# 31-tap depthwise convolution by four shifted copies in 32-column groups, and another order of the stages

**Profile.** How to read it: one execution, slowest core, us unless ns; L and a number is a source line. 1 busy time by engine, 2 the same in 40 slices (tenths; PEclk the granted TensorE clock), 3 DMA queues, 4 the chain that set the end, 5 groups by cost and what they waited for, 6 DMA issues and landing times.

```text
span 3576.9 us, 56683 instructions; the slowest of 8 cores (3520.0 to 3576.9 us)
## 1 busy us (share of the span) xinstructions
PE 3095.3 (87%) x16536; PEld 1537.2 (43%) x16536; DVE 2041.6 (57%) x3591; ACT 1699.1 (48%) x3320; POOL 1500.0 (42%) x1301
## 2 busy tenths in 40 slices
PE   3677887778827899999999887888989999999997
PEld 2433333333313455555555443444445555555553
DVE  4445565555516456676665464565565556766654
ACT  2444455444425455566555433433355555655553
POOL 1133322334244344555544444444464445554443
PEclk8899999989968999999999998998999999999998
DMA  5012210221139312222221845462391112222211
GB/s 110 25 51 71 68 49 27 71 72 48 48 87 171 65 32 58 64 64 64 64 57 26 139 107 117 96 155 67 106 177 46 30 53 64 64 64 64 64 27 50
DMA packets 172881, 257.80 MB, mean 72 GB/s; under 512 B 14624, under 2 KB 145696, under 8 KB 172576
## 3 DMA queue, kind: packets, MB, share of 16 engines
q1 hardware_dynamic: 124704, 205.10, 20.3%
q0 software_dynamic: 47872, 49.06, 9.8%
HBM read 234.97 MB, written 68.18 MB: 85 GB/s over the span
## 4 chain that ended last, share of the span: by engine, by line
PE 68%; DMA 10%; POOL 6%; issue 6%; DVE 4%; ACT 4%; SPq 1%; another core or an unknown queue 0%; DVEq 0%; POOLq 0%; ACTq 0%
PE ps L1076 33%; PE ps L1057 20%; PE ps L1093 4%; PE ps L360 3%; PE ps L394 3%; DMA xq<-xT 2%; PE ps L373 2%; DMA xrr<-xsB 2%; DMA xf<-xsB 2%; PE ps L280 2%; POOL accm L780 1%; POOL xf L1279 1%; POOL fm L801 1%; DMA xsA<-xf 1%; ACT pb L471 1%
## 5 line engine op out<-in xcount | busy, mean ns | idle before, releaser
L1220 DVE SCALAR_TENSOR_TENSOR y<-ps,smallt,y 128x456 f32<-128x456 f32 (+2 forms) x1584 | 984.2, 682 | 667.4 <-ACT y L1160 667.3
L1076 PE MATMUL ps<-hn,WA 128*128 128x458 bf16 (+2 forms) x6336 | 1249.9, 358 | 15.3 <-DVE y L1220 8.5
L1076 PEld LDWEIGHTS ps<-hn,WA 128*128 128x128 bf16 x6336 | 618.8, 98 | 637.7 <-issue 26.3
L1057 PE MATMUL ps<-actr,WA 128*128 128x456 bf16 (+3 forms) x3744 | 726.1, 356 | 14.7 <-DMA WA<-wdn 14.7
L1160 ACT ACTIVATE y<-ps,smallt 128x456 f32<-128x456 f32 (+2 forms) x792 | 497.9, 639 | 377.7 <-PE ps L1076 373.6
L1294 POOL TENSOR_TENSOR actr<-y 128x456 bf16<-128x456 f32 (+2 forms) x396 | 467.8, 1181 | 458.3 <-ACT y L1138 289.4
L1057 PEld LDWEIGHTS ps<-actr,WA 128*128 128x128 bf16 x3744 | 366.7, 98 | 370.0 <-issue 17.7
L1266 POOL TENSOR_TENSOR acc<-acc,sqr 128x458 f32<-128x458 f32 (+5 forms) x270 | 316.2, 1171 | 325.1 <-ACT sqr L1111 315.6
L1093 PE MATMUL ps<-hn,WA 128*128 128x458 bf16 (+1 forms) x1728 | 357.8, 368 | 2.2 <-DVE actr L1248 2.1
L1279 POOL TENSOR_TENSOR xf<-xf,xrr 128x456 f32<-128x456 f32 (+3 forms) x216 | 246.5, 1146 | 245.9 <-DVE xf L1204 187.6
L1187 ACT ACTIVATE xf<-ps 128x456 f32<-128x456 f32 (+3 forms) x216 | 120.5, 558 | 477.4 <-PE ps L1057 477.4
(11 more groups left out here) (129 smaller groups left out, 2868.8 us busy)
## 6 DMA issues: line engine op xcount, KB each, us to landing
xf<-xsA SPq DMA_DIRECT2D x128, 229.0 KB, 4.8
xrr<-xsA SPq DMA_DIRECT2D x128, 228.0 KB, 4.0
WA<-wup POOLq DMA_DIRECT2D x20, 1024.0 KB, 23.7
xm<-xT SPq DMA_DIRECT2D x64, 256.0 KB, 4.6
xq<-xT SPq DMA_DIRECT2D x64, 256.0 KB, 3.3
xsA<-fm SPq DMA_DIRECT2D x64, 256.0 KB, 2.6
xf<-xsB SPq DMA_DIRECT2D x64, 229.0 KB, 6.1
xsB<-xf SPq DMA_DIRECT2D x64, 228.0 KB, 2.9
```

What stands on the lines that cost most here:

```text
L1057: mm = eng.matmul(b[:, 0:w], lhsT=lhs(k, m), rhs=actr[k][:, 0:w], start=k == 0, stop=k == nk - 1)
L1076: mm = eng.matmul(b[:, 0:n], lhsT=w_up(p, j, half, c), rhs=hn[:, c, 0:n], start=c == 0, stop=c == 7)
L1220: eng.scalar_tensor_tensor(out=y[q % NY][:, 0:w], in0=bank(G, "up", j, half)[:, 1 - tap:n - 1 - tap], scalar=sc(wcol + 1 - tap), in1=y[q % ...
```

**Timings so far.**

| | us |
|---|---|
| time, median of 3 runs | 3566.63 (from 3564.93) |
| the profiled execution: its own time, and its span | 3578.5, 3576.9 |
| TensorE / VectorE / ScalarE / GpSimd busy | 3095.3 / 2041.6 / 1699.1 / 1500.0 |
| convolution matmuls (`ps<-abuf,DG`, 1116 of them) busy, whole mixer | 249.9 |

**Task.**

```python
D_MODEL, SEQ, BATCH, A_CH, A_CONV, D_FF = 1024, 16384, 2, 512, 31, 2816

def conv_attn_mixer(h, ...):                     # layer 0
    a_lin, a_gate, q, k, v = split(h @ w_in)
    a = a_lin * sigmoid(a_gate)                  # 512 channels
    a = causal_dwconv(a, a_conv_w) + a_conv_b    # 31 taps, each channel by itself
    a = silu(layer_norm(a, a_ln_g, a_ln_b))
    q, k = partial_rope(q), partial_rope(k)
    o = sliding_window_attention(q, k, v, sinks) # window 128, 8 q heads, 2 kv heads
    return concatenate([a, o]) @ w_out

def short_conv_mixer(h, w_in, conv_w, w_out):    # layer 1
    b_gate, c_gate, u = split(h @ w_in, 3)
    return (b_gate * causal_dwconv(c_gate * u, conv_w)) @ w_out

def reference(x, ...):
    for i in range(2):
        m = mixer_i(rms_norm(x, mix_norm_pre[i]))
        x = x + rms_norm(m, mix_norm_post[i])
        f = conv_glu_ffn(rms_norm(x, ffn_norm_pre[i]))
        x = x + rms_norm(f, ffn_norm_post[i])
    return x
```

**Modification.** The gated channels `ab` are stored in device memory (`a_d`), and read back four times, shifted by 0, 1, 2 and 3 tokens; partition 32k + p of `xs` holds channel p of a group of 32 at shift k. A chunk's convolution is then 8 x 4 matmuls: each contracts 128 partitions (32 channels at 4 shifts, so four taps; the 32nd tap is zero) and writes 32 partitions, the four groups one after another in program order with `tile_position` 0, 32, 64, 96. The weights `DG` are made by one VectorE instruction. There are two `hm`, and the next h is a step of its own (H), chunk by chunk; C is one step, L, R, N follow in the same round as C, and D and the attention's last block of a tile come in the round after. The layer norm's subtraction is GpSimd's. In the second stage the sum of squares in a short-convolution tile comes in the middle of the output projection, no longer after the seventh of eight groups.

```diff
+    a_d = nc.dram_tensor("a_d", [512, 32 + T], BF16).ap()
...
-        DG = sb("DG", [128, 124 * 128], BF16, m)
-        identh = sb("identh", [128, 128], BF16, m)
+        DG = sb("DG", [128, 128, 32], BF16, m)
...
-        hm = sb("hm", [128, 8, NT], BF16, m)
+        hm = [sb("hm%d" % i, [128, 8, NT], BF16, m) for i in range(2)]
...
-        abuf = [sb("abuf%d" % c, [128, 30 + NT], BF16, m) for c in range(4)]
+        ab = [sb("ab%d" % c, [128, NT], BF16, m) for c in range(4)]
+        xs = [sb("xs%d" % c, [128, 4, 28 + NT], BF16, m) for c in range(4)]
...
-        FULL = (("Q", 0), ("L", 0), ("Q", 1), ("R", 0), ("T", 0), ("G", 0), ("N", 0), ("S", 0, 0), ("T", 1), ("E", 0, 0), ("Q", 2),
-                ("S", 0, 1), ("D", 0), ("E", 0, 1), ("D", 1), ("S", 1, 0), ("D", 2), ("E", 1, 0), ("S", 1, 1), ("D", 3), ("E", 1, 1),
-                ("P", 0, 0), ("D", 4), ("P", 0, 1), ("Q", 3), ("T", 2), ("D", 5), ("V", 0), ("S", 2, 0), ("D", 6), ("E", 2, 0),
-                ("S", 2, 1), ("D", 7), ("E", 2, 1), ("O", 0), ("P", 1, 0), ("G", 1), ("P", 1, 1), ("U", 0), ("T", 3), ("S", 3, 0),
-                ("G", 2), ("E", 3, 0), ("V", 1), ("F", 0), ("F", 1), ("S", 3, 1), ("G", 3), ("E", 3, 1), ("F", 2), ("F", 3), ("O", 1),
-                ("P", 2, 0), ("F", 4), ("F", 5), ("C", 0, 0), ("P", 2, 1), ("X", 0), ("X", 1), ("C", 0, 1), ("F", 6), ("F", 7), ("V", 2),
-                ("P", 3, 0), ("X", 2), ("X", 3), ("C", 1, 0), ("P", 3, 1), ("O", 2), ("X", 4), ("X", 5), ("C", 1, 1), ("V", 3),
-                ("X", 6), ("X", 7), ("C", 2, 0), ("C", 2, 1), ("W", 0), ("O", 3), ("C", 3, 0), ("C", 3, 1))
+        FULL = (("Q", 0), ("X", 0), ("X", 1), ("P", 3, 0), ("G", 0), ("X", 2), ("X", 3), ("P", 3, 1), ("Q", 1), ("T", 0), ("V", 3), ("G", 1),
+                ("X", 4), ("X", 5), ("O", 3), ("T", 1), ("S", 0, 0), ("G", 2), ("X", 6), ("X", 7), ("S", 0, 1), ("E", 0, 0), ("Q", 2),
+                ("E", 0, 1), ("G", 3), ("S", 1, 0), ("W", 0), ("D", 0), ("T", 2), ("H", 0), ("H", 1), ("S", 1, 1), ("E", 1, 0), ("D", 1),
+                ("H", 2), ("H", 3), ("C", 0), ("E", 1, 1), ("P", 0, 0), ("D", 2), ("H", 4), ("H", 5), ("P", 0, 1), ("Q", 3), ("V", 0),
+                ("D", 3), ("H", 6), ("H", 7), ("C", 1), ("S", 2, 0), ("T", 3), ("O", 0), ("D", 4), ("S", 2, 1), ("E", 2, 0), ("C", 2),
+                ("P", 1, 0), ("E", 2, 1), ("D", 5), ("P", 1, 1), ("C", 3), ("S", 3, 0), ("V", 1), ("D", 6), ("E", 3, 0), ("S", 3, 1),
+                ("D", 7), ("O", 1), ("E", 3, 1), ("P", 2, 0), ("L", 0), ("P", 2, 1), ("U", 0), ("R", 0), ("V", 2), ("F", 0), ("F", 1), ("N", 0),
+                ("O", 2), ("F", 2), ("F", 3), ("F", 4), ("F", 5), ("F", 6), ("F", 7))
...
+                j = i - 1 if st[0] in "DUF" or st[0] in "PVO" and st[1] == 3 else i
...
-        def mpe_c(eng, i, c, part):
+        def mpe_c(eng, i, c):
+
             q, n = 4 * i + c, mt[i][1]
-            if part == 0:
-                bk = y_get(eng, "C", q)
-                eng.wait_ge(s_a, q + 1)
-                if q == 0:
-                    eng.wait_ge(s_diag, 124)
-            bk = yb("C", q)
-            for j in range(16) if part == 0 else range(16, 31):
-                col = (c * 31 + j) * 128
-                mm = eng.matmul(bk[:, 0:n], lhsT=DG[:, col:col + 128], rhs=abuf[c][:, j:j + n], start=j == 0, stop=j == 30)
-            if part == 1:
-                mm.then_inc(s_c, 1)
+            bk = y_get(eng, "C", q)
+            if q == 0:
+                eng.wait_ge(s_diag, 1)
+            eng.wait_ge(s_xs[c], 64 * (i + 1))
+            for k in range(8):
+                for g in range(4):
+                    mm = eng.matmul(bk[32 * g:32 * g + 32, 0:n], lhsT=DG[:, (4 * c + g) * 8 + k, :], rhs=xs[c][:, g, 28 - 4 * k:28 - 4 * k + n],
+                                    start=k == 0, stop=k == 7, tile_position=(0, 32 * g), skip_group_check=True)
...
-        def mdve_h(eng, i):
+        def mdve_h(eng, i, c):
             n = mt[i][1]
             eng.wait_ge(s_mrs, mpre_no(i) + 1)
-            if i > 0:
-                eng.wait_ge(s_glu, 4 * i)
-            for c in range(8):
-                eng.scalar_tensor_tensor(out=hm[:, c, 0:n], in0=xm[:, c, 0:n], scalar=sc(SC_GAIN + c), in1=rsx[:, 0:n],
-                                         op0=ALU.mult, op1=ALU.mult).then_inc(s_h, 1)
+            if i > 1:
+                eng.wait_ge(s_glu, 4 * (i - 1))
+            eng.scalar_tensor_tensor(out=hm[i % 2][:, c, 0:n], in0=xm[:, c, 0:n], scalar=sc(SC_GAIN + c), in1=rsx[:, 0:n],
+                                     op0=ALU.mult, op1=ALU.mult).then_inc(s_h, 1)
...
             if i > 0:
-                w = mt[i - 1][1]
-                eng.wait_ge(s_c, q - 3)
-                eng.tensor_copy(out=abuf[c][:, 0:30], in_=abuf[c][:, w:w + 30]).then_inc(s_car, 1)
-                eng.wait_ge(s_car, q - 3)
-            elif c == 0:
-                eng.wait_ge(s_zero, 6)
-            eng.wait_ge(s_tg, q + 1)
-            eng.scalar_tensor_tensor(out=abuf[c][:, 30:30 + n], in0=tg[:, 0:n], scalar=1.0, in1=yb("G", q, 1)[:, 0:n], op0=ALU.add,
+                eng.wait_ge(s_aw, 16 * (q - 3) + 64)
+            eng.scalar_tensor_tensor(out=ab[c][:, 0:n], in0=tg[:, 0:n], scalar=1.0, in1=yb("G", q, 1)[:, 0:n], op0=ALU.add,
                                      op1=ALU.mult).then_inc(s_a, 1)
...
-                eng.tensor_tensor(out=ac[c][:, 0:n], in0=ac[c][:, 0:n], in1=mean[:, 0:n], op=ALU.subtract).then_inc(s_t1, 1)
...
-                            c = st[1]
-                            eng.wait_ge(s_identh, 2)
-                            for j in range(31):
-                                col = (c * 31 + j) * 128
-                                eng.tensor_scalar(out=DG[:, col:col + 128], in0=identh[:], scalar1=sc(SC_C31 + c * 31 + j), scalar2=None,
-                                                  op0=ALU.mult).then_inc(s_diag, 1)
+                        mdve_g(eng, j, st[1])
+                        if j == 0 and st[1] == 0:
+
+                            eng.wait_ge(s_cst, 16)
+                            eng.scalar_tensor_tensor(out=DG[:], in0=cst[:, 1152:1184].unsqueeze(1).to_broadcast([128, 128, 32]), scalar=0.5,
+                                                     in1=sc(SC_C31, 128).unsqueeze(2).to_broadcast([128, 128, 32]), op0=ALU.mult,
+                                                     op1=ALU.mult).then_inc(s_diag, 1)
...
+        def mpool_n(eng, j):
+            n = mt[j][1]
+            eng.wait_ge(s_mean, j + 1)
+            for c in range(4):
+                eng.tensor_tensor(out=ac[c][:, 0:n], in0=ac[c][:, 0:n], in1=mean[:, 0:n], op=ALU.subtract).then_inc(s_t1, 1)
...
+        def msp_a(eng, i, c):
+
+            (s, n), q = mt[i], 4 * i + c
+            eng.wait_ge(s_a, q + 1)
+            eng.dma_start(out=a_d[c * 128:c * 128 + 128, 32 + s:32 + s + n], in_=ab[c][:, 0:n]).then_inc(s_aw, 16)
+            eng.wait_ge(s_aw, 16 * (q + 1) + 64)
+            if i > 0:
+                eng.wait_ge(s_c, q - 3)
+            for k in range(4):
+                lo = 32 + s - 28 - k
+                eng.dma_start(out=xs[c][32 * k:32 * k + 32, :, 0:28 + n],
+                              in_=a_d[c * 128:c * 128 + 128, lo:lo + 28 + n].rearrange("(g p) t -> p g t", p=32)).then_inc(s_xs[c], 16)
...
+                    if st[0] == "G":
+                        msp_a(eng, j, st[1])
+                    elif st[0] == "H" and j + 2 < NM:
+                        msp_x(eng, j + 2, st[1])
...
-            return 18 if is_mlp(G) else 6
+            return 18
...
-            if G + 1 < NG and j == slot_stat_pre(G):
+            if is_mlp(G) and G + 1 < NG and j == slot_stat_pre(G):
...
-            for m, k0, k1 in order:
+            for at, (m, k0, k1) in enumerate(order):
+                if not is_mlp(G) and at == 2 * early and G + 1 < NG:
+
+                    pe_sum(eng, pre_no(G + 1), tiles[G + 1][2])
...
-    for c in range(4):
-        small[:, SC_C31 + c * 31: SC_C31 + (c + 1) * 31] = c31[:, c * 128:(c + 1) * 128].T
+
+    taps = np.concatenate([c31[::-1], np.zeros((1, 512), f32)], axis=0)
+    small[:, SC_C31:SC_C31 + 128] = taps.reshape(8, 4, 4, 4, 32).transpose(1, 4, 2, 3, 0).reshape(128, 128)
```

More of the change, by code:

```diff
@@ L29 @@
 SC_C31 = 64
-SC_CB = 188
-SC_LNG = 192
-SC_LNB = 196
+SC_CB = 192
+SC_LNG = 196
+SC_LNB = 516
 SC_SINK = 200
@@ L40 @@
 SC_FR = 500
-SC_N = 516
+SC_N = 520
 NT = 512
@@ L57, in build_program @@
     small_d = din("small", [128, SC_N])
-    cst_d = din("cst", [128, 128 + 2 * 512])
+    cst_d = din("cst", [128, 128 + 2 * 512 + 32])
     w1in_d = din("w1in", [D, WIN_EXT])
@@ L89, in build_program @@
         m = es.enter_context(ExitStack())
-        cst = sb("cstt", [128, 128 + 2 * 512], BF16, m)
+        cst = sb("cstt", [128, 128 + 2 * 512 + 32], BF16, m)
         WQ = sb("WQ", [128, 8 * 768], BF16, m)
@@ L106, in build_program @@
         posf = sb("posf", [128, NBLK], F32, m)
-        kid = sb("kid", [128, NBLK * 16], I32, m)
         cosr = sb("cosr", [128, NBLK, 16], F32, m)
```

(159 more changed lines are left out.)

15 lines of the change are left out of this document (7 added, 8 removed).

**After the run.** New time over old: 0.9405, so faster.

The changed kernel takes 3360.36 us (median) beside 3571.52; the ratio is 0.9405, 95% interval 0.9394 to 0.9417, or 212 us less. 3367 us was forecast. The time agrees; its two largest terms do not, and they miss in opposite directions. Of every kernel some executions run with the cores of one half of the chip at a lower clock and take some per cent longer; ratios and traces here are of executions without that.

The account below looks back on a forecast made before the run. TensorE was taken to bound the mixer, up to about 1,050 us. Gains of 135 (convolution) + 10 (weights) + 54 (short convolution) = 199 us took 3566 to about 3367 us; range 3270 to 3460.

Parts of the forecast that it names:

- its two largest terms: 135 us in the mixer from the shorter convolution, and 54 us in the second stage from the moved sum of squares.
- Four groups side by side, about 2 us a chunk: Mixer convolution: four 32-column matmuls run at once, so a chunk falls from 7.3 to about 2 us.
- All of it was on the path: Mixer: all of the about 180 us of TensorE work removed over 36 chunks was on the path; 135 counted.
- the attention's waits and VectorE would eat a quarter of the gain: Mixer: VectorE, over 60 us a tile, and attention's waits then show through, leaving 135 of about 180 us.
- Transfers hidden: Mixer: writes and reads of the shifted copies are issued well before the convolution and should stay hidden.
- 10 us for the weights in one instruction: Convolution weights: one VectorE instruction in place of 124 adds 10 us of gain.
- 54 us from the sum of squares in the short convolution: Second stage: TensorE's 105.4 us wait for the next tile's sum shrinks, 6 us for each of nine tiles.
- TensorE could do 10 us of other work while waiting: Gated short convolution: the change puts some 10 us of TensorE's later matmul work ahead of the sum.
- The route to "no gain" that was named: Convolution groups run in turn, 7.6 us a chunk, and transfers delay it 5 us a tile: 3560 us; within 2% 0.07.

**Why the time came out as forecast, and which steps did not.**

The main cause of the 212 us is in the mixer: the convolution's matmuls run four at a time on 32-column groups (1.91 us a chunk, 7.3 before), in an order that has the next tile's h ready long before it is needed. Each needs the other. In the mixer, by the start of the stage behind it, the new convolution alone cost 30.3 us, the new order alone gained 22.2 us, and both together gained 187.6 us.

- **Four groups side by side, about 2 us a chunk: right.** 1.91 us. With all 32 matmuls of a chunk in one group, their number and sizes unchanged, each took 0.221 us and the kernel 3520 us.
- **"All of it was on the path", 135 of 180 us counted: this step failed.** It was argued from TensorE's busy share of about 80% and not from what the convolution stood in front of. In the order of before the shorter convolution did not shorten the path at all, since the long one had covered GpSimd's sum of squares and VectorE's eight instructions for the next tile's h (`hm`). With the new convolution alone TensorE waited 116.3 us for that sum and 48.4 us for `hm` in seven tiles, where it had waited 31.2 and 1.9 us, its granted clock in the middle of the mixer fell from about 0.94 to about 0.8, and the whole kernel took 1.0103 of the time before. In the new order nearly all of the work taken out is on the path: with all 32 matmuls in one group and nothing else changed, the mixer ended 162.7 us later, beside an estimated 175 us more matmul time (34 full-size chunks of 32 x 0.221 in place of 32 x 0.060 us). With the old convolution in the new order, the making of its weights included, it ended 165.4 us later. So the convolution with its weights was worth 165 us where the sum had 135 + 10, and the order 22, for which the sum had no term.
- **That the attention's waits and VectorE would eat a quarter of the gain: not so.** VectorE rose from 57 to 73 of 100 us, and TensorE still has waits in the attention, but 162.7 of the 175 us above, nine tenths, reached the mixer's end.
- **The early next h is what makes it pay.** With the squares, their sum and the next h late in the list again, and all else of the change kept, 129.2 us of the mixer's gain were lost and TensorE waited 149.7 us for it in 600 us. (That list was not tuned, so this is an upper figure.) The other parts of the new order (two h in memory, the layer norm in the same round, the output projection a round later) were not tried singly.
- **Transfers hidden: right for the copies.** A copy lands 3.0 us after its issue (median) and no wait for one ended last ahead of the convolution. Whether the added traffic slows the other transfers was not separated: with the new convolution alone GpSimd's waits for its own load of x rose from 48.9 to 69.3 us in 780 us.
- **10 us for the weights in one instruction: about right, and not separated cleanly.** In the new order the first layer-norm sum came at 109.8 us with 31 full matmuls a chunk and 93 instructions for the weights, and at 95.0 us with 32 matmuls in one group, as long each, and one instruction for the weights. By the end of the mixer the two kernels were 2.7 us apart.
- **54 us from the sum of squares in the short convolution: mis-sized, 24 to 27 us.** That is what the change lost with the sum back in its old place. The step that failed was that TensorE could do 10 us of other work while waiting. The wait for the sum did go (105.4 to 2.4 us), but the output matmuls moved ahead of it need gated products (33.4 us of wait), and the next tile waits for a bank that ScalarE frees (20.3 us), for h (4.9 us) and for products (3.7 us): 65 us of the 107.5 that the two kinds of wait had been before. A gated product starts with an activation of ScalarE, whose list has the squares of that same sum ahead of it, and a square waits for the transfer of its chunk of x. Ahead of each of the five waits of 3 us or more for a product (3.00 to 4.68 us) ScalarE had waited 3.23 to 4.08 us for such a transfer. It waited for such transfers before too (73.1 us then, 68.4 now), so the moved work met a delay that had stood ahead of the sum as well. The 42.8 us less of waiting shrink to about the 31.5 us by which the second stage was shorter, since another wait for a bank came up (3.5 us) and the output and gate matmuls of all tiles were busy 8.7 us longer (726.1 + 357.8 us before, 740.4 + 352.2 after).

The forecast of 3367 us beside 3360 is thus partly luck: 43 us too little for the mixer (145 with the weights, 187.6 measured), about 27 too much for the second stage. The route to "no gain" that was named, four groups one after another, can be priced: without its other half, late transfers, it would have ended at 3520 us, still 1.3% faster.

**What to carry to other kernels.**

Before pricing a cut in the busiest engine's work, ask what waits would stand there without that work: read on the timeline when the next dependent input (here the next h) is ready, and count as gain only what lies beyond it. Where such a chain is hidden under the work to be cut, move the chain first or together with it; each of the two alone may measure as nothing or worse (here 0.9880 and 1.0103 of the time before, both together 0.9405). A wait moved from one place of an in-order list to a later one is worth less than its length, since the work moved ahead of it has inputs from the same engines and transfers.

**What the runs showed of the hardware.**

- Matmuls that contract 128 partitions into different groups of 32 columns of TensorE run at the same time, weight loads included: 32 loads and 32 matmuls of 512 columns in 1.91 us. Interleaved by group they fill 0.060 us each, eight in a row per group 0.142 (their starts show two at a time), all in one group 0.221. So the order in which the groups are issued is worth 78 us here. Going in and out of this mode cost about 0.1 us each: the convolution starts at 407.01 us, where the four full matmuls ahead of it started at 406.06 and four take 0.86 elsewhere; its eight sets of 0.216 us end at 408.74, and the next matmul starts at 408.86.
- An exposed wait can cost clock as well. With the new convolution alone, TensorE's granted clock was 0.78 to 0.80 of full in the middle of the mixer, against 0.93 to 0.95, and 16 matmuls behind two waits of 14.47 and 7.16 us, with 3.7 us of work between them, took 5.28 us, not 2.76: the lower of the two levels, 1.2 and 2.4 GHz.
- VectorE and GpSimd slow each other when both read from SBUF. The eight `hn` took 4.93 us before and 7.63 us when they fell beside GpSimd's adds; the eight `hm` took 5.39 us in the mixer before and 7.40 us with the new convolution alone, when two of GpSimd's adds fell on them. The single instructions (shortest, median and longest in ns), first `hn` before, then `hn` in the change, then `hm` with the new convolution alone:

```profile
L1196 DVE SCALAR_TENSOR_TENSOR hn<-xf,smallt,rsn x8: 687/690/691, 2241.1 to 2245.4; 128x458 bf16<-128x458 f32 x8
```

```profile
L1218 DVE SCALAR_TENSOR_TENSOR hn<-xf,smallt,rsn x8: 685/692/1594, 2100.3 to 2106.4; 128x458 bf16<-128x458 f32 x8
```

```profile
L577 DVE SCALAR_TENSOR_TENSOR hm<-xm,smallt,rsx x8: 739/748/1753, 440.5 to 447.1; 128x512 bf16<-128x512 f32 x8
```

The loss is in whole instructions: five `hn` took 0.69 us, and the three that started behind the start of an add took 1.58 to 1.59, each ending 0.5 us after that add; the adds beside them took 1.35 to 1.36 us, later ones 1.15. The Trainium skill, "SBUF — State Buffer", section SBUF: two separate sides, says that a VectorE instruction with two SBUF inputs and a GpSimd instruction that reads SBUF contend for a shared pair of ports, and that the one that starts second is blocked until the first is done. The trace agrees closely: each of the three `hn` lost 0.9 us of the 1.1 us that the add still had to run.
